# RWKV stage: elementwise work moved from VectorE to GpSimd and ScalarE, projections cut into generator steps

**Trace summary.** One profiled execution on the slowest core, in us unless ns is written; L12 is line 12 of the kernel. 1 busy time (PEld: TensorE's weight loads), 2 busy tenths in 40 slices (PEclk: granted clock), 3 DMA queues, 4 the chain that ended last, 5 costly groups with the idle time before them and its releaser, 6 DMA issues. The chain is left out here.

```text
span 1673.5 us, 25919 instructions; the slowest of 8 cores (1640.6 to 1673.5 us)
## 1 busy us (share of the span) xinstructions
PE 879.8 (53%) x9744; PEld 513.3 (31%) x9744; DVE 677.3 (40%) x1250; ACT 468.6 (28%) x844; POOL 72.4 (4%) x84
## 2 busy tenths in 40 slices
PE   0227555352446434463354633453083871699999
PEld 0003232221334223432244312453031430244444
DVE  0024444255565455764645556464120322012211
ACT  0326456323322323223232132332020104111100
POOL 1010000100010000100001000000000000000110
PEclk9999755575566555675555755555586985799999
DMA  9164364250013000310005000000726030663593
GB/s 186 21 87 105 92 95 64 38 77 1 2 22 50 1 9 2 49 22 1 9 2 70 1 1 7 2 2 8 164 37 101 6 45 0 101 96 56 54 128 83
DMA packets 71978, 79.37 MB, mean 47 GB/s; under 512 B 25648, under 2 KB 65584, under 8 KB 70064
## 3 DMA queue, kind: packets, MB, share of 16 engines
q0 software_dynamic: 65152, 59.04, 25.9%
q1 hardware_dynamic: 6704, 18.68, 3.4%
HBM read 127.31 MB, written 9.44 MB: 82 GB/s over the span
## 5 line engine op out<-in xcount | busy, mean ns | idle before, releaser
L182 PE MATMUL pf<-sb_hT,sb_ws 128*128 128x512 bf16 x1328 | 313.4, 397 | 167.0 <-DMA sb_ws<-win 125.5
L182 PEld LDWEIGHTS pf<-sb_hT,sb_ws 128*128 128x128 bf16 x1328 | 133.3, 101 | 338.8 <-issue 197.3
L182 PE MATMUL pf<-sb_PN,sb_NT 64*64 64x128 bf16 (+1 forms) x1536 | 85.5, 277 | 132.3 <-ACT sb_NT L216 79.2
L182 PEld LDWEIGHTS pf<-sb_PN,sb_NT 64*64 64x64 bf16 x1536 | 68.7, 153 | 142.4 <-issue 142.4
L201 DVE TENSOR_TENSOR sb_PN<-pf,sb_PN 128x256 bf16<-128x256 f32 x144 | 62.8, 451 | 105.8 <-ACT sb_PN L216 66.1
L182 PE MATMUL pf<-sb_Sall,sb_G 64*64 64x64 bf16 x256 | 32.8, 239 | 128.5 <-ACT sb_Sall L198 62.5
L216 ACT ACTIVATE sb_PN<-pf 128x256 bf16<-128x256 f32 (+1 forms) x144 | 58.3, 408 | 116.9 <-DVE sb_PN L201 83.1
L201 DVE TENSOR_TENSOR sb_actb<-sb_sl,pf 128x512 bf16<-128x512 f32 x44 | 30.3, 688 | 143.3 <-PE pf L182 143.3
L182 PE MATMUL pf<-sb_actb,sb_ws 128*128 128x512 bf16 x352 | 76.1, 379 | 0.9 <-DVE sb_actb L201 0.9
L198 ACT ACT_TABLE_LOAD x23 | 29.5, 1283 | 134.9 <-PE pf L182 109.8
L182 PEld LDWEIGHTS pf<-sb_Sall,sb_G 64*64 64x64 bf16 x256 | 20.0, 123 | 152.0 <-issue 151.9
(11 more groups left out here) (183 smaller groups left out, 1495.3 us busy)
## 6 DMA issues: line engine op xcount, KB each, us to landing
sb_ws<-wada POOLq DMA_DIRECT2D x12, 1024.0 KB, 24.8
sb_natb<-tbl POOLq DMA_DIRECT2D x8, 1280.0 KB, 11.3
sb_ws<-w POOLq DMA_DIRECT2D x10, 1024.0 KB, 11.4
sb_ws<-win POOLq DMA_DIRECT2D x7, 1024.0 KB, 25.1
sb_ws<-w POOLq DMA_DIRECT2D x8, 704.0 KB, 11.8
sb_xTa<-xT SPq DMA_DIRECT2D x1, 4096.0 KB, 20.7
sb_xTm<-xT SPq DMA_DIRECT2D x1, 4096.0 KB, 21.5
yT<-sb_yo SPq DMA_DIRECT2D x16, 256.0 KB, 2.0
```

The lines of the kernel that those rows point to most:

```text
L182: self.op("pe", lambda e: e.matmul(out, lhsT, rhs, start=start, stop=stop), r=[lhsT, rhs], w=[out])
```

**Timings so far.**

| what | us |
|---|---|
| median of 2 runs (1671.15 to 1673.29) | 1672.22 |
| profiled execution: own time / span of its slowest core | 1675.07 / 1673.5 |
| spans of the 8 cores | 1640.6 to 1673.5 |
| busy: PE / DVE / ACT / POOL | 879.8 / 677.3 / 468.6 / 72.4 |
| pipes of a second half, which run without prep (889.8 to 934.4) | 44.6 |
| both pipe parts of the first round (416.7 to 530.7) | 114.0 |
| a DVE pass of the normalisation, 128x1024 | 1.22 |
| the last tail, alone (1136.3 to about 1179) | 43 |

**Task.**

```python
u = _centred_shift(u, mu)               # u + mu0*(prev-u) + mu1*(next-u)
r, k, v, wd, ad, gd = split(u)
w_soft = -softplus(-(w0 + tanh(wd) @ w_up)) - 0.5
decay = exp(-exp(w_soft)); iclr = sigmoid(a0 + ad @ a_up)
kk = l2norm(k * k_k);  k_dir = k * (1 + (iclr - 1) * k_a)
# per direction, over time: s = s*w + (s @ -kk) (kk*iclr)^T + v k_dir^T ;  y = s @ r
y = layernorm(y_f + y_b) * ln_g + ln_b
out = (y + sum(r * k_bonus * r_k) * v) * (sigmoid(gd) @ g_up)
```

**Patch.** Three things are done. `inproj_shift` becomes a generator with nine yields (two per bank of matmuls, one per eviction, three in the shift), `head` hands these on, and the scaling eviction goes from VectorE (`ts`) to ScalarE (`act`). In `prep`, up to eight elementwise operations per direction go from VectorE to GpSimd and one eviction goes to ScalarE, with more yields: 30 steps where there were 15. In `tail`, the square and four passes of the normalisation go to GpSimd, with two more yields. The helpers `pfl`, `rel` and `run` are moved up unchanged.

```diff
-            def inproj_shift(w, ti, q, dest):
-                pa, pb_ = pf(), pf()
+            def inproj_shift_g(w, ti, q, dest):
+                pa, pb_ = pfl(), pfl()
                 for th, pp in enumerate((pa, pb_)):
                     for kc in range(8):
                         S.mm(...)
+                        if kc % 4 == 3:
+                            yield
                 for th, pp in enumerate((pa, pb_)):
                     S.copy("act", Uraw[:, th * 512:(th + 1) * 512], pp[:])
-                    S.ts("dve", dest[:, th * 512:(th + 1) * 512], pp[:], dcol(DV_C0 + q), ALU.mult)
+                    S.act(dest[:, th * 512:(th + 1) * 512], pp[:], AF.Identity, scale=dcol(DV_C0 + q))
+                    rel([pp])
+                    yield
                 S.stt(dest[:, 1:T], Uraw[:, 0:T - 1], pcol(PV_MU0 + q), dest[:, 1:T], ALU.mult, ALU.add)
+                yield
                 S.stt(dest[:, 0:T - 1], Uraw[:, 1:T], pcol(PV_MU1 + q), dest[:, 0:T - 1], ALU.mult, ALU.add)
+                yield
...
+                yield
...
+            def inproj_shift(w, ti, q, dest):
+                run(inproj_shift_g(w, ti, q, dest))
...
                 for ti, dest in enumerate((Rp, Kp, Vp)):
-                    inproj_shift(w, ti, 3 + rd * 3 + ti, dest)
-                    yield
+                    yield from inproj_shift_g(w, ti, 3 + rd * 3 + ti, dest)
                 mod_group(4 + 2 * rd)
                 mod_group(5 + 2 * rd)
...
-                S.copy("dve", Vtm[p][:].rearrange("p c v -> p (c v)"), PB[:])
+                S.copy("act", Vtm[p][:].rearrange("p c v -> p (c v)"), PB[:])
...
-                    S.ts("dve", LW[:], LW[:], LWC, ALU.mult, LWC, ALU.add)
-                    S.scan(C[:], smask[:], LW[:], 0.0, ALU.mult, ALU.add)
...
-                    S.ts("dve", IC[:], IC[:], 0.5, ALU.mult, 0.5, ALU.add)
-                    S.ts("dve", Dx[:], IC[:], pcol(PV_KA + rd), ALU.mult, dcol(DV_OMKA + rd), ALU.add)
-                    S.tt("dve", KD[:], Kp[:, hs], Dx[:], ALU.mult)
+                    S.ts("pool", LW[:], LW[:], LWC, ALU.mult, LWC, ALU.add)
+                    S.ts("pool", IC[:], IC[:], 0.5, ALU.mult, 0.5, ALU.add)
+                    yield
+                    S.scan(C[:], smask[:], LW[:], 0.0, ALU.mult, ALU.add)
+                    S.ts("pool", Dx[:], IC[:], pcol(PV_KA + rd), ALU.mult, dcol(DV_OMKA + rd), ALU.add)
+                    yield
+                    S.tt("pool", KD[:], Kp[:, hs], Dx[:], ALU.mult)
+                    yield
                     S.stt(PBd[d][:, hs], Rp[:, hs], dcol(DV_RK05 + rd), KD[:], ALU.mult, ALU.mult)
-                    S.tt("dve", IC[:], kkn[:], IC[:], ALU.mult)
+                    S.tt("pool", IC[:], kkn[:], IC[:], ALU.mult)
...
-                        S.tt("dve", LW[:], Dx[:], LW[:], ALU.add)
+                        S.tt("pool", LW[:], Dx[:], LW[:], ALU.add)
...
-                    S.tt("dve", ARd[:, :, 1, :], v3(Rp[:, hs]), v3(E0[:]), ALU.mult)
+                    S.tt("pool", ARd[:, :, 1, :], v3(Rp[:, hs]), v3(E0[:]), ALU.mult)
...
-                    S.tt("dve", BKd[:, :, 0, :], v3(IC[:]), v3(E0[:]), ALU.mult)
+                    S.tt("pool", BKd[:, :, 0, :], v3(IC[:]), v3(E0[:]), ALU.mult)
...
-                                          (BKd[:, :, 0, :], ABd[:, :, 1, :], "dve"),
+                                          (BKd[:, :, 0, :], ABd[:, :, 1, :], "act"),
...
-                S.tt("dve", Yq[:], Yf[:], Yf[:], ALU.mult)
+                S.tt("pool", Yq[:], Yf[:], Yf[:], ALU.mult)
+                yield
...
-                S.tt("dve", Yq[:], Yf[:], b16(st4[:, 0, :]), ALU.subtract)
-                yield
-                S.tt("dve", Yq[:], Yq[:], b16(st4[:, 3, :]), ALU.mult)
-                S.tt("dve", Yq[:], Yq[:], g16(lnp[p][:, 0, :]), ALU.mult)
-                yield
-                S.tt("dve", Yq[:], Yq[:], g16(lnp[p][:, 1, :]), ALU.add)
+                S.tt("pool", Yq[:], Yf[:], b16(st4[:, 0, :]), ALU.subtract)
+                yield
+                S.tt("pool", Yq[:], Yq[:], b16(st4[:, 3, :]), ALU.mult)
+                yield
                 S.tt("dve", Yf[:], Vt[:], b16(st4[:, 5, :]), ALU.mult)
+                S.tt("pool", Yq[:], Yq[:], g16(lnp[p][:, 0, :]), ALU.mult)
+                yield
+                S.tt("pool", Yq[:], Yq[:], g16(lnp[p][:, 1, :]), ALU.add)
                 yield
```

More of the change, by code:

```diff
@@ L290, in pf, with pfl, rel, run @@
             raise RuntimeError("no free psum bank")
+        def pfl():
+            t = pf()
+            live.add(t.name)
+            return t
+        def rel(banks):
+            for t in banks:
+                live.discard(t.name)
+        def run(*gens):
+            gens = list(gens)
+            while gens:
+                for g_ in list(gens):
+                    try:
+                        next(g_)
+                    except StopIteration:
+                        gens.remove(g_)
         wsi = [0]
@@ L611, in f128 @@
                 return ap.rearrange("p a b -> p (a b)")
[L613 to L629, removed]
             def head(rd):
```

**Outcome.** Change in run time: +1.8%.

The changed kernel takes 1702.1 us (median of 9 runs) against 1671.6 us before (8 runs): 1.0178 times as long, 95% interval 1.0156 to 1.0200, about 30 us. In some executions of a kernel the cores of one half of the chip were granted a lower clock (about 0.69 against 0.71) and the time was some per cent longer; the ratios here leave these out.

A forecast was written before the change was run, and what follows sets the result against it. The prediction took the RWKV stage to be bound by handovers between engines in program order, none full. Three boundaries +81, last tail +4 and pipe parts -24 gave +61 us: 1733 us, range 1675 to 1795.

The forecast's parts named there:

- The scan between rounds: 16-step state scan between rounds: from 66 us to an estimated 32 with projections in short pieces, a gain of 34.
- The preparation and the V transposes: Between rounds, after the whole tail: preparation with GpSimd's slower operations and V transposes puts 37 us on the path.
- The weight loads: Two modulation loads behind GpSimd's five normalisation passes: landing takes 24.8 us, some 4 hidden, so TensorE waits about 20.
- GpSimd's passes: Normalisation in every tail: each pass over 1,024 columns costs about 1 us more than 1.22, 4 us per tail.
- a boundary would cost 27 us: Between rounds: -34+37+20+4 = +27 us for each boundary; three make +81.
- The finer pieces: Pipe-and-preparation part of a round: better overlap for the first direction, second left behind the pipes; -6 us a round, -24 in all.
- the lone pieces: Outside boundaries and pipe parts: the last tail was put at +4 us.
- the order of the lists: RWKV stage: time is a chain of handovers between engines working in program order, which the generators decide; sum +61 us.
- The rival told with the forecast: Loads land during the tail, pipes hide most preparation: boundaries +5 each, pipe parts -13 each, 1635 us; faster by over 2%: 0.13.

**Why the forecast had the direction right and the size wrong.**

The forecast was 61 us slower; the measured loss is 30 us, inside the range given but half the size.

The main cause of the loss is the work that the change gave to GpSimd. With that work back on VectorE and the new order kept, the kernel takes 0.9724 of the time before (46 us faster) instead of 1.0178 (30 us slower): 76 us. Of these, 28 are weight loads: GpSimd issues them too, its list is in order, and the normalisation passes stand ahead of them. With only the loads moved to the front of the list the kernel is level with the one before (1.0008). The other 48 go with the operations themselves. A boundary between rounds (from the start of a state scan to the start of the next round's second preparation) takes 97.8 us with them on GpSimd and 88.9 on VectorE; in it a preparation that stands alone takes 6 us more and a normalisation 4. Not all of this need be GpSimd's own pace: VectorE operations with two inputs in SBUF took about twice as long beside it (1.66 us instead of 0.74). The new order of the pieces, with ScalarE's small part, is by itself a gain, 46 us, which hid most of that price.

The steps of the forecast, one by one. A pipe part is what lies between two boundaries: the chunk pipes of a round with its second preparation, then the pipes alone.

- The scan between rounds would shrink from 66 to 32 us once the projections are cut small. Right: 28 us.
- The preparation and the V transposes would come after the tail and cost 37 us on the path. Right: about 40 us (597 to 637 at the first boundary).
- The weight loads would go out behind the normalisation, and TensorE would wait about 20 us. The mechanism is right, the size too large: 15.2, 14.6 and 12.1 us at the three boundaries; 28 us of device time came back when the loads were moved.
- GpSimd's passes would lengthen each normalisation by 4 us. Right: 12.4 to 17.1 us.
- So a boundary would cost 27 us; by marks in the trace it costs 28 (81.2 to 109.1). This agreement is partly luck. Per boundary the scan gave back 39 us where 34 was put, the preparation with the transposes cost 40 instead of 37, the modulation with its waits 15 instead of 20, and the tail 12 instead of 4: the last 10 us of its normalisation, which ran beside the next pipes before, now stand in the boundary too.
- The finer pieces would save 6 us in the pipe part of a round, 24 in all. This is the step that failed, in size and not in kind: by the same marks it fell from 118.7 to 102.4 us, 16 a round and 65 over four rounds. Before, pipes and preparation nearly added up: 71.5 us together in the first round, against 41.6 for that round's pipes without it and 32 for a preparation alone. With 30 steps instead of 15, pipes and the first direction together end after 45.9 us, the second direction then stands alone for 17.3, as the forecast said, and the whole takes 63. In the first round, which has no tail ahead of it, the pipe part fell by 10.8 us; four times that is 43 us, an estimate of what the finer pieces gave where 24 was put. The other 22 are in the three rounds where the end of the tail's normalisation used to run into the pipe part and has left it. The forecast did not count that, nor that it would cost the boundaries about as much.
- Of the lone pieces the forecast counted 4 us in the last tail (measured 3) and left out the first preparation, 6 us.

In sum 3 x 28 + 9 - 65 = +28 us, against 81 + 4 - 24 = +61.

Where the forecast looked for the cause, in the order of the lists, it was half right. Moving the same operations to GpSimd and ScalarE in the old order, with no load late, already costs 34 us (1.0204), as much as the whole measured loss; the forecast gave the slower operations only 4 us a tail and a few in the preparation. Relief of VectorE brought nothing that can be seen: the pipe part is 118.7 us long before, 119.2 with the work moved in the old order, and 100.8 with the work on VectorE in the new order. Along the other path, starting from the moved operations, the finer steps of preparation and tail give back 49 us (1.0204 to 0.9911), and the finer projections take 45 (0.9911 to 1.0178): 28 by the late loads; the other 16 remain with the loads moved to the front, where the preparation still stands behind the tail. How the finer projections would do with all work on VectorE against whole ones was not tried.

The rival told with the forecast (boundaries cost only 5 us, pipe parts give back 13) had the pipe part nearly right (16) and the boundary wrong (28).

**What to carry to other kernels.**

Work moved from a half-idle engine to an idle but slower one lengthens every chain that runs through it; ask what waits for the result, not how full the engines are. Look at single executions and not only at means: two engines that work side by side may each take longer, and a mean does not show when. An engine that issues loads must not have long work ahead of them in its list: issue them at the start of the stage, wherever their use stands. When two programs are woven step by step, the number of steps of each decides which ends first, so count the steps before adding yields.

**What the runs showed of the hardware.**

GpSimd took 1.26 us for a two-input product of 128x512 float32 values (the `sb_KD` group) where VectorE took 0.69 in the kernel before, 1.8 times as long. The Trainium skill, page "GPSIMD Engine Reference", section 3.1, states 1.96 times for an addition of 2,048 columns; the trace agrees roughly.

In the changed kernel the two engines lengthened each other's operations. VectorE's operations with two inputs in SBUF took longer where GpSimd ran beside them: 1.65 to 1.67 us instead of 0.74 for one (`sb_PBd`, 12 and 4 executions), 1.74 instead of 0.68 for another (`sb_Dx`, 4 and 4), 2.92 instead of 1.28 for the shift of V (`sb_Vp`, 3 and 7). Products of the chunk pipes with one input in PSUM (`sb_AB`) took 0.42 us with GpSimd beside them and without. The Trainium skill, page "SBUF — State Buffer", section "Who interferes with whom", states that a VectorE instruction with two SBUF inputs contends with a GpSimd instruction that reads SBUF. These rows agree.

GpSimd paid as well: a normalisation pass (`sb_lnpt`) took 2.13 us alone and 2.87 beside the shift of V. The pass with `sb_st`, of the same size and types, took 2.94 us every time, but each time a VectorE product had started just ahead of it and kept its 1.2 us:

```profile
568.88 1.23 DVE L201 TENSOR_TENSOR sb_Yf<-sb_Vtm,sb_st 128x1024 f32<-128x1024 bf16 x1 [4.44 <-POOL sb_Yq L201]
568.92 2.94 POOL L201 TENSOR_TENSOR sb_Yq<-sb_Yq,sb_st 128x1024 bf16<-128x1024 bf16 x1
```

Whether the way in which `sb_st` is repeated over the columns costs anything is therefore not shown. Summed over the RWKV stage of the changed kernel, VectorE's lengthened operations took 29 us more than at their shortest execution; what share of the 48 us this makes up was not measured apart from GpSimd's own length.
